# The key mask of the prompt's attention A: from a matmul into PSUM to an add on VectorE with a separate row maximum

### What does this kernel compute?

```python
logits = jnp.einsum('btkgd,btjkd->btkgj', qg, k_sel).astype(f32) * (D_A ** -0.5)
bias = bias_a[t5_bucket(rel)].astype(f32)
logits = jnp.where(valid[:, :, None, None, :], logits + bias, NEG)
p = jax.nn.softmax(logits, axis=-1).astype(v.dtype)
o = jnp.einsum('btkgj,btjkd->btkgd', p, v_sel)
```

### What was edited?

For the prompt, the identity matmul that wrote the mask goes, and the first product of queries and keys opens the accumulation. VectorE's eviction becomes a scalar_tensor_tensor that adds the far bias and the mask from SBUF, with no accumulated maximum; a tensor_reduce over the whole row in SBUF takes the (negated) maximum. The waits for the mask move from TensorE to VectorE, and the next mask's load waits for VectorE's evictions. The sample's path stays.

```diff
-                    sp.wait_ge(logits_done, first_chunk[first_of(b - 1)])
+                    sp.wait_ge(chunk_out, first_chunk[first_of(b - 1)])
...
                     dve.wait_ge(logits_done, c + 1)
-                    dve.tensor_scalar(prob[:, n % RING, c0:c0 + w], ps[:, c % 3, 0:w], far[:, u:u + 1], None, ALU.add,
-                                      ALU.max, accum_out=chunk_max[:, n % RING, j:j + 1]).then_inc(chunk_out, 1)
+                    if sample:
+                        dve.tensor_scalar(prob[:, n % RING, c0:c0 + w], ps[:, c % 3, 0:w], far[:, u:u + 1], None, ALU.add,
+                                          ALU.max, accum_out=chunk_max[:, n % RING, j:j + 1]).then_inc(chunk_out, 1)
+                    else:
+                        if j == 0 and u == 0:
+                            dve.wait_ge(mask_in[b % SLOTS] if b >= 2 else masks_set, 16 * (b // 2) if b >= 2 else 2)
+                        dve.scalar_tensor_tensor(out=prob[:, n % RING, c0:c0 + w], in0=ps[:, c % 3, 0:w],
+                                                 scalar=far[:, u:u + 1], in1=mask[:, b % SLOTS, c0:c0 + w], op0=ALU.add,
+                                                 op1=ALU.add).then_inc(chunk_out, 1)
                 dve.wait_ge(chunk_out, first_chunk[n + 1])
-                dve.tensor_reduce(neg_max[:, n % RING:n % RING + 1], chunk_max[:, n % RING, 0:len(chunks(n))], AX.X, ALU.max,
+                logits_of = chunk_max[:, n % RING, 0:len(chunks(n))] if sample else prob[:, n % RING, 0:width[b]]
+                dve.tensor_reduce(neg_max[:, n % RING:n % RING + 1], logits_of, AX.X, ALU.max,
                                   negate=True).then_inc(max_made, 1)
...
-                    pe.matmul(bank[:, 0:w], s.ident_b[:, :], mask[:, slot, c0:c0 + w], start=True, stop=False)
+                    if sample:
+                        pe.matmul(bank[:, 0:w], s.ident_b[:, :], mask[:, slot, c0:c0 + w], start=True, stop=False)
+                    if not sample:
+                        pe.matmul(bank[:, 0:w], q_hi[:, slot, u * P:(u + 1) * P], k_hi[:, kv, c0:c0 + w], start=True,
+                                  stop=False)
...
                     for q_, k_ in ((q_hi, k_hi), (q_hi, k_lo), (q_lo, k_hi)):
-                        last = pe.matmul(bank[:, 0:w], q_[:, slot, u * P:(u + 1) * P], k_[:, kv, c0:c0 + w],
-                                         start=False, stop=q_ is q_lo)
+                        if sample or q_ is q_lo or k_ is k_lo:
+                            last = pe.matmul(bank[:, 0:w], q_[:, slot, u * P:(u + 1) * P], k_[:, kv, c0:c0 + w],
+                                             start=False, stop=q_ is q_lo)
```

More of the change, by code:

```diff
@@ L1099, in take_logits @@
             def take_logits(n):
-                u = units[n][1]
+                b, u = units[n]
                 if n >= RING:
@@ L1190, in _ @@
                 pe.wait_ge(table_made, 1)
-            else:
-                pe.wait_ge(masks_set, 2)
             def logits(n):
@@ L1202, in logits @@
                     pe.wait_ge(q_made, qblocks.index(b) + 1)
-                    if not sample and b >= 2:
-                        pe.wait_ge(mask_in[slot], 16 * (b // 2))
                 for j, (c0, w) in enumerate(chunks(n)):
```

### What does the profiler show before the change?

The page is one execution under the profiler, slowest core; times in us unless marked ns, Lnnn a source line. Parts: engine busy times, 40 slices in busy tenths (PEclk is TensorE's granted clock), DMA queues, the critical chain, the costliest instruction groups (busy, mean ns, idle before and its releaser), DMA issues. The chain is left out here.

```text
span 3375.6 us, 47356 instructions
## 1 busy us (share of the span) xinstructions
PE 3148.7 (93%) x17837; PEld 2975.9 (88%) x17837; DVE 1325.3 (39%) x2169; ACT 850.0 (25%) x1753; POOL 881.5 (26%) x652
## 2 busy tenths in 40 slices
PE   5999999999999999999999987975778999999997
PEld 5999999999999999999999986754667999978875
DVE  5003362737282721695000007754994111120411
ACT  4112112131312212211011115533653111031422
POOL 1222211122121222122122214422552222143453
PEclk7999999999999999999999998986998999999999
DMA  4232322222222222222633224234325333263442
GB/s 145 81 98 61 84 62 70 79 64 79 59 69 76 61 79 74 58 63 77 103 98 87 80 64 118 57 88 91 69 55 161 117 111 115 72 227 101 143 159 100
DMA packets 356871, 308.47 MB, mean 91 GB/s; under 512 B 34744, under 2 KB 316440, under 8 KB 353224
## 3 DMA queue, kind: packets, MB, share of 16 engines
q1 hardware_dynamic: 328384, 244.02, 25.9%
q10 hardware_dynamic: 28360, 62.72, 6.6%
HBM read 232.31 MB, written 74.43 MB: 91 GB/s over the span
## 5 line engine op out<-in xcount | busy, mean ns | idle before, releaser
L594 PE MATMUL banks<-h_hi,w_in_tile_hi 128*128 128x384 f32 (+3 forms) x3664 | 823.4, 331 | 10.0 <-POOL w_in_tile_lo L464 7.5
L594 PE MATMUL banks<-h_lo,w_in_tile_hi 128*128 128x384 f32 (+3 forms) x3664 | 821.2, 330 | 0.0
L594 PE MATMUL banks<-h_hi,w_in_tile_lo 128*128 128x384 f32 (+3 forms) x3664 | 821.1, 330 | 0.0
L464 POOL TENSOR_TENSOR w_in_tile_lo<-w_in_tile_raw,w_in_tile_hi 128x512 fp32r<-128x512 f32 x312 | 406.2, 1303 | 1541.5 <-ACT w_in_tile_hi L484 1541.5
L594 PEld LDWEIGHTS banks<-h_hi,w_in_tile_hi 128*128 128x128 f32 (+1 forms) x3664 | 633.4, 188 | 23.0 <-POOL w_in_tile_lo L464 8.1
L594 PEld LDWEIGHTS banks<-h_hi,w_in_tile_lo 128*128 128x128 f32 (+1 forms) x3664 | 631.4, 187 | 1.2
L594 PEld LDWEIGHTS banks<-h_lo,w_in_tile_hi 128*128 128x128 f32 (+1 forms) x3664 | 628.5, 187 | 1.6
L484 ACT CAST w_in_tile_hi<-w_in_tile_raw 128x512 fp32r<-128x512 f32 x312 | 192.9, 620 | 1347.2 <-PE banks L594 1264.1
L761 DVE MAX8 top<-score 128x8 f32<-128x384 f32 (+6 forms) x224 | 247.1, 1103 | 33.0 <-DVE score L764 1.1
L764 DVE MATCH_REPLACE8 score<-top,score 128x384 f32<-128x384 f32 (+6 forms) x224 | 242.9, 1084 | 0.0
L2102 PE MATMUL banks<-w_out_tile_hi,m_hi 128*128 128x512 f32 x576 | 226.5, 393 | 14.9 <-DVE m_lo L2032 13.2
(11 more groups left out here) (243 smaller groups left out, 3570.3 us busy)
## 6 DMA issues: line engine op xcount, KB each, us to landing
w_in_tile_raw<-in_w_in SPq DMA_DIRECT2D x312, 256.0 KB, 2.9
product<-spill ACTq DMA_DIRECT2D x70, 544.0 KB, 3.4
w_out_tile_raw<-in_w_out SPq DMA_DIRECT2D x128, 256.0 KB, 3.1
u_b<-product SPq DMA_DIRECT2D x32, 544.0 KB, 6.2
merged<-u_b ACTq DMA_DIRECT2D x16, 544.0 KB, 7.4
x_rows<-in_x_prompt SPq DMA_DIRECT2D x8, 1024.0 KB, 5.3
b_q_raw<-product SPq DMA_DIRECT2D x16, 512.0 KB, 7.5
w_br_tile_raw<-in_w_br_b SPq DMA_DIRECT2D x64, 128.0 KB, 2.9
```

Source lines behind the costliest of these rows:

```text
L464: pool.tensor_tensor(s.w_lo[:, q, :, :], s.w_raw[:, q, :, :], s.w_hi[:, q, :, :].bitcast(F32), ALU.subtract).then_inc(lo_made, 1)
L594: last = pe.matmul(ps[0:m, 3 * slot + c, 0:w], w_[:, q, kq, 0:m], h_[:, k, t0:t0 + w], start=(k == 0 and w_ is s.w_hi and h_ is s.h_hi), s ...
```

### How fast was the old version?

| quantity | value |
|---|---|
| median of 3 runs | 3377.52 us (3373.89 to 3378.17) |
| the profiled execution | 3377.38 us, span 3375.6 us |
| granted clock, whole span | 0.967 |
| TensorE busy, whole span | 3148.7 us (93%) |
| VectorE busy, whole span | 1325.3 us (39%) |
| prompt's attention A, from the first mask matmul | about 2032 to 2222 us |
| VectorE's short maximum, L1109, in it | 64, 9.9 us, mean 154 ns |
| VectorE's reads of the accumulator, L1106, in it | 96, 7.9 us, mean 83 ns |
| VectorE's wait for ScalarE's eviction, L1125, in it | 20.5 us in 12 waits, longest 3.1 us |
| VectorE's wait for the exponential, L1114, in it | 10.1 us in 34 waits |

### What was expected?

TensorE was taken to set the pace of the prompt's attention A before the change, VectorE after it. VectorE's about 171 us of work plus about 23 us idle made 194 us, 4 us longer: 3381 us, between 3370 and 3395.

### Faster or slower?

Slower: a run takes 0.63% more time than it did.

The changed kernel takes 3397.86 us (median of 4, 3396.27 to 3398.43) against 3376.85 us for the kernel before in the same session: a ratio of 1.0063, 95% interval 1.0045 to 1.0080, slower by about 21 us. The profiled execution took 3397.34 us, its span is 3395.6 us and its mean granted clock 0.966.

A forecast was written before the change was run, and what follows sets the result against it.

The forecast's parts named there:

- TensorE sets the pace before the change, and the removed matmuls give back 16.6 us: Prompt's attention A: TensorE sets the pace; dropping the mask matmuls returns about 72 x 0.23 = 16.6 us.
- the forecast of 194 us for the stretch: Prompt's attention A, 2032 to 2222 us of the profile: 194 us after the change, 4 us longer than before.
- VectorE, and not TensorE, sets the pace after the change: Prompt's attention A: VectorE rises from 145 to about 171 us, TensorE falls from 173 to 157, so VectorE sets the pace.
- The eviction costs the same with a mask operand: VectorE's eviction in the prompt's attention A: still about 0.67 us for 512 columns with the mask operand in SBUF.
- VectorE gets 26 us more: the pass, less the small maximum and the accumulator reads: VectorE, prompt's attention A: pass up to 43.8 us, less small maximum 9.9 and accumulator reads 7.9, adds some 26 us.
- About 23 of VectorE's 45 us of idle time stay: Prompt's attention A: of VectorE's 45 us idle, about 23 stay, for waits at value matmuls and the exponential before the reciprocal.
- this chain: Prompt's attention A: the exponential must end before VectorE's reciprocal, and the later maximum lengthens that chain; no separate size given.
- the likeliest class: Whole kernel: within 0.2% of the time before, chance 0.45; slower by over 0.2% had 0.40, faster 0.15.
- The other side, a maximum that runs faster over SBUF than over PSUM: Prompt's attention A: faster SBUF maximum, TensorE's lead hides most VectorE waits; stage 180 us, kernel 3367; faster by over 0.2%: 0.15.

### Why was the prediction wrong?

The main cause of the 21 us is the second pass over the logits on VectorE, an engine whose work was already in the path of this stage while TensorE's mask matmuls were not. With everything else of the change kept and only that pass replaced by a maximum over two constants, the kernel takes 3376.36 us, 0.9997 of the time before. Of the loss, 9.7 us are VectorE's time for the pass, which stay when the pass is kept but the exponential no longer awaits it (3386.04 us); the other 12 us come from the exponential, which starts only after the whole pass and so keeps VectorE waiting at the reciprocal and at the next block's queries (15.0 us in the stage, the 158.86 us before and 181.41 us after between the first and the fourteenth output store; 4.3 us with the exponential freed).

**TensorE sets the pace before the change, and the removed matmuls give back 16.6 us.** This step failed. TensorE was recorded busy for 41.10 of 42 us in the last block, but removing the mask matmul alone from the kernel before left the time at 3376.79 us, 0.9998 of before (0.9988 to 1.0008; 16.6 us would have been 0.995), and putting it back into the changed kernel left that at 3398.60 us. The records of matmuls overlap (0.39 us long, 0.23 us apart), so a full TensorE row did not mean that TensorE set the pace. VectorE's timeline showed more: in three of the four units of a group in the last block it waited 0.25 us at most, with 3.03 us from one reciprocal to the next. In the fourth it waited 2.91 us for ScalarE's eviction behind TensorE's value matmuls; without the mask matmul that wait was 2.74 us. The 16.6 us did not enter the forecast of 194 us for the stretch, which was added up from VectorE's work and idle time. That VectorE, and not TensorE, sets the pace after the change held: the matmuls put back cost nothing.

**The eviction costs the same with a mask operand.** This held: 742 ns against 743 ns for 512 columns. The 0.67 us that the forecast gave for it is the distance between the starts of two evictions; the accumulator's read of 83 ns is a record of its own and no part of the 743 ns.

**VectorE gets 26 us more: the pass, less the small maximum and the accumulator reads.** This term was mis-sized. Over the stretch of the forecast, which starts with the stage's first matmul and was 190 us long before, VectorE's busy time rose from 145.18 to 180.55 us, by 35.4 us. The 7.9 us of accumulator reads were booked as a saving, yet each read lies beside the next eviction or under the end of its own: evictions and reads together held VectorE for 56.72 us before, the new evictions for 55.75 us, so 1.0 us was saved. And the pass took 48.2 us over the 64 rows where 43.8 us was worked out from the widest shape, since narrow rows cost more for each column (286 ns for 128 columns, 1220 ns for 1,024). These two add 11.3 us to the 26; some 2 us went the other way, in VectorE's scaling of rows (10.60 us before, 9.48 after) and in records that overlap more.

**About 23 of VectorE's 45 us of idle time stay.** This term was mis-sized too: 32.1 us stayed (the stretch's 212.65 us less 180.55). Only VectorE's wait around the value matmuls shrank, in the stage from 15.9 to 5.8 us. Its waits at the reciprocal and at the next block's queries were 14.7 us before and 15.0 us after: the added work did not fill them, because the exponential starts later along with it; with the exponential freed they were 4.3 us. The prediction named this chain and still let half of the idle time go.

Together the two terms put the stretch at 212.65 us where 194 was forecast, and the kernel at 3397.86 us, above the range of 3370 to 3395 and slower than the 3381 given. Slower was right as a direction; the likeliest class had been no clear change.

**The other side, a maximum that runs faster over SBUF than over PSUM.** It did not: 1220 ns over SBUF and 1216 ns over PSUM for 1,024 columns.

### What carries over to other kernels?

Before pricing work that moves between engines, walk one period of the loop on the timeline of each engine: look for the engine that runs its program with next to no gap, and test it by taking work off it. A busy share near one on TensorE is no proof, since its records overlap. Work moved onto the engine in the path is paid in part even where that engine looks a quarter idle: here some 33 us of added VectorE time cost 9.7 us when no other engine waited for its result. A result that another engine waits for is paid a second time, as a wait, when that other engine's answer comes back to the first: that was the other 12 us. A maximum that rides on an eviction was nearly free here; a pass of its own cost 21 us.

### What was not expected of the hardware?

An accumulator read of 83 ns on VectorE is hardly time to save here: it starts at the same instant as the next eviction (both at 2191.13) or lies under the end of its own (2191.80), and without the 96 reads VectorE's evictions were shorter by 1.0 us in all, not by 7.9 us.

TensorE's granted clock over the stage was lower where it waited longer for VectorE: 0.99 with 8.3 us of such waits in the kernel before, 0.96 with 13.2 us when the mask matmul alone was left out, 0.92 with 24.8 us in the changed kernel. These are single profiles, and not all fall in line: with the pass kept but off the exponential's path it was 0.96 with 20.0 us, with the mask matmul put back into the changed kernel 0.94 with 16.7 us. In the changed kernel value matmuls of 512 columns start 0.43 us apart in a narrow block, and 0.23 us apart in the last one. TensorE's timeline there:

```profile
2082.46 0.63 PE L1257 MATMUL banks<-pt_lo_p,v_hi_p 128*128 128x512 f32 x1
2082.89 0.63 PE L1257 MATMUL banks<-pt_hi_p,v_lo_p 128*128 128x512 f32 x1
...
2218.88 0.39 PE L1257 MATMUL banks<-pt_lo_p,v_hi_p 128*128 128x512 f32 x1
2219.11 0.39 PE L1257 MATMUL banks<-pt_hi_p,v_lo_p 128*128 128x512 f32 x1
```

These fit the two levels of 1.2 and 2.4 GHz. The Trainium skill, "TensorE: Matmul & The Clock Gate", section "Part 1: The HAM clock gate (the "warmup" mystery)", has the clock follow how busy TensorE has been; the trace agrees in that the changed kernel's stage was granted 0.92, and 0.94 with the mask matmuls put back in. The clock is not what most of the loss is made of: with the matmuls back the stage took 181.25 us against 181.41, and in the last two groups of the stage, at a clock of 1.00 before and after, the change still cost 3.4 us (35.82 against 32.39). How much the slow matmuls of the narrow blocks cost by themselves was not tried; what shows of them on VectorE is its wait for the eviction that stands behind them, from the first to the sixth store 1.0 us in the changed kernel and 0.3 us before.
